# Order of side taps, gate evictions and ScalarE copies in a two-layer hybrid decoder kernel

## The chip, the cores and the metric

The kernel runs on the eight cores of one Trainium2 chip. Every core runs the same program on its own share of the sequence, and no core talks to another. The time is the device time of the slowest core, in microseconds (us). The engines are named as in the profile: PE (TensorE), PEld (its weight loads), DVE (VectorE), ACT (ScalarE), POOL (GpSimd), SP (SyncE, which here only issues DMAs).

## What is computed

Layer 0 is a convolution mixer, layer 1 is dilated attention over one shared set of keys and values; each layer ends with a gated embedding add. Cut to what matters:

```python
def mixer_a(u, w_in, conv_w, conv_b, ln_g, ln_b, w_out):
    a, b, z = jnp.split(u @ w_in, 3, axis=-1)          # 2048 channels each
    glu = a * jax.nn.sigmoid(b)
    y = causal_depthwise_conv(glu, conv_w)             # 31 taps
    y = jax.nn.silu(layernorm(y + conv_b, ln_g, ln_b))
    return (y * jax.nn.silu(z)) @ w_out

def mixer_b(u, w_in, q_g, w_out, k_sh, v_sh, pos):     # 16 heads of 64
    # per head: three groups (window, step) = (128,1), (512,4), (2048,16)
    q = rope_partial(rmsnorm(q_all[:, :, g], q_g[g]), pos)
    o, lse = dilated_attention(q, k_sh, v_sh, window // dil, dil)
    # groups merged by their softmax denominators, then
    return (o.reshape(B, S, ATTN_WIDTH) * jax.nn.silu(gate)) @ w_out
```

## The kernel before

Each core owns 128 queries and works out the 704 tokens that these need. Products with weights are made in three parts: a weight block `W_raw` (128x1024, one DMA from SP, three slots) is rounded by ACT into `W_hi` (`weights_hi`, L958), POOL subtracts and gets `W_lo` (`low`, L485), and PE multiplies both (`gemm`, L608). Four slots of `W_hi` and `W_lo` are in use in turn. The DMA of a block into `W_raw` waits until the `W_lo` of the block three places earlier is done.

**The convolution stage (up to about 477 us).** The 2048 channels run as 16 tiles c of 128. Each tile has a gemm b, a gemm a and a gate gemm z. DVE sums 23 of the 31 taps in PSUM (`convolve`, L1516, L1520). The eight side taps go another way: ACT makes a product for each (`side_products`, L1048), POOL adds them up in `part` (`add_products`, L518), and ACT copies the sum into the PSUM accumulator (`seed`, L1056), from which DVE goes on. The products are made in the stages `STAGES = ((1, 3), (3, 6), (6, SIDE))`. Two buffers hold the products, so ACT's product k waits for POOL's add k-2. For the LayerNorm, POOL also adds up each finished tile and its square (`add_channel`, L526 and L530; the square is made by ACT, `channel_square`, L1062).

Eleven z gemms (z5 to z15, the list `Z_LAST`) trail behind the last a gemm. They use two PSUM banks in turn, so z gemm i+2 can start only when ACT has evicted z gemm i (`z_out`, L1071: silu out of PSUM, then the `weights_hi` of the block four places on, then the store to DRAM). POOL's `low` for that block follows in POOL's own written order. In the gemm of z12 two small products (`mean_stat`, `square_stat`, L629) sum over the channels; they wait for POOL's last adds. DVE then starts the LayerNorm at L1531, once both products and ACT's two copies of the mean (L1140, L1141) are done.

**The attention stage (from about 866 us).** All engines run through 16 heads s = 0 to 15, two to a pair. In an even head ACT does the softmax exponential (`exps`, L1301), then `weights_hi` of two blocks (L958) for the queries of the pair after next, then `copy_turned(s - 1)` (L1308, the turned probabilities from PSUM), `gate_copy` (L1314), and two tiny steps on the query norms (L1282, L1288). In an odd head it does `query_copy` (L1292), `exps`, two `weights_hi`, `copy_turned`. Even heads up to s = 10 and odd heads up to s = 9 have such blocks. Behind each `W_hi` POOL makes its `W_lo`. PE in a pair: `scores` (L838) of the even head, `turn_probs` (L850), half of a `project` (L801), `scores` of the odd head, `turn_queries` (L827), `weigh_values` (L860, which waits for the two copies of the even head), `turn_probs`, and the other half of `project` (which waits for the two `W_lo` of the even head). DVE in a pair: the masked maxima of the even head (L1673, from PSUM), the query steps (L1640 to L1659), two adds on `prob` (L1682, L1687), a step of the key rotation, then the maxima of the odd head, again L1682 and L1687, two `gl` scalings (L1697), `oT` (L1706), and a rotation step (up to s = 9). Each engine's order is the written one; semaphores do the rest.

Of the kernel before, what the change touches and what calls it, by code (L numbers as in the profile page):

```python
# [30 lines left out]
CT = CH // P  # L31
PK = PLE // P
PAIRS = KT
# [31 lines left out]
STAGES = ((1, 3), (3, 6), (6, SIDE))  # L65
# [37 lines left out]
Z_LAST = [AT0["z", c] for c in range(CT - TRAIL, CT)]  # L103
# [66 lines left out]
def build(nc, xT, xkT, p0T, p1T, vecs_in, w_in, w1_in, cs_in, qcs_in, qgain_in, ident_in, blk_in, mask_in, out):  # L170
    z_dram = nc.dram_tensor("z_dram", (CT * P, NK), F32, kind="Internal").ap()

    with ExitStack() as ctx:
# [232 lines left out]
        def z_bank(i):  # L406
            return (GZ, GB)[(TRAIL - 1 - i) % 2]
# [5 lines left out]
        def vec(col):  # L413
            return vecs[:, col:col + 1]
# [68 lines left out]
        def _(pool):  # L483
# [26 lines left out]
            def add_products(c, lo, hi):  # L510
                for k in range(lo, hi):
                    g = c * (SIDE - 1) + k - 1
                    pool.wait_ge(prod_ready, g + 1)
                    if k == 1:
                        pool.wait_ge(part_first, c + 1)
                    else:
                        pool.wait_ge(part_add, g)
                    pool.tensor_tensor(part[:, c % 2, :], part[:, c % 2, :], prod[:, g % 2, :],  # L518
                                       ALU.add).then_inc(part_add, 1)

            def add_channel(c):

                pool.wait_ge(y_ready, 2 * (c + 1))
                if c:
                    pool.wait_ge(sum_add, c)
                pool.tensor_tensor(sum_y[:, :], sum_y[:, :], Y[:, c, :], ALU.add).then_inc(sum_add, 1)  # L526
                pool.wait_ge(sq_ready, c + 1)
                if c:
                    pool.wait_ge(sq_add, c)
                pool.tensor_tensor(sum_sq[:, :], sum_sq[:, :], R[:, :], ALU.add).then_inc(sq_add, 1)  # L530
# [4 lines left out]
            for c in range(CT):  # L535
                n = AT0["b", c] + PARTS
                if c == 1:
                    pool.wait_ge(w_split, max(DVE_LOW) + 1)
                if n not in DVE_LOW:
                    low(n)  # L540
                if c:
                    add_products(c - 1, *STAGES[2])
                if n + 1 not in DVE_LOW:
                    low(n + 1)
                add_products(c, *STAGES[0])
                for z in Z_WITH[c]:
                    low(z + PARTS)
                if c < CT - 1:
                    add_products(c, *STAGES[1])
                if c >= 2:  # L550
                    add_channel(c - 2)
            for i, n in enumerate(Z_LAST[:TRAIL - STATS_AT]):
                if i == TRAIL - STATS_AT - 1:
                    add_channel(CT - 1)
                low(n + PARTS)
                if i < 2:
                    add_products(CT - 1, *STAGES[1 + i])
                if i == 2:
                    add_channel(CT - 2)

            def center(c):
                pool.tensor_tensor(Y[:, c, :], Y[:, c, :], mean, ALU.subtract).then_inc(y_cent_pool, 1)
# [387 lines left out]
        def _(act):  # L950
# [92 lines left out]
            def side_products(c, lo, hi):  # L1043
                for k in range(lo, hi):
                    g = c * (SIDE - 1) + k - 1
                    if g >= 2:
                        act.wait_ge(part_add, g - 1)
                    act.activation(prod[:, g % 2, :], tap(c % 2, k), ACT.Copy,  # L1048
                                   scale=vec(V_CW + c * TAPS + k)).then_inc(prod_ready, 1)
# [39 lines left out]
            for c in range(1, CT):  # L1089
                n = AT0["b", c]  # L1090
                act.wait_ge(gemm_done, n + 1)
                if c:
                    act.wait_ge(glu_ready, 2 * c)
                tables(SIGMOID)
                act.activation(SIG[:, :], GB, ACT.Sigmoid).then_inc(sig_ready, 1)
                weights_hi(n + PARTS)
                if c:
                    if c == 1:
                        side_products(0, *STAGES[1])
                    side_products(c - 1, *STAGES[2])  # L1100
                    if 1 < c < CT - 1:
                        seed(c - 1)
                weights_hi(n + 1 + PARTS)
                if c == CT - 1:
                    z_out(Z_LAST[0], z_bank(0))
                    seed(c - 1)
                first_product(c)
                side_products(c, *STAGES[0])
                for z in Z_WITH[c]:
                    z_out(z, GZ)  # L1110
                if c >= 2:
                    channel_square(c - 2)
                if c < CT - 1:
                    side_products(c, *STAGES[1])
            for i, n in enumerate(Z_LAST[:TRAIL - STATS_AT]):
                if i == TRAIL - STATS_AT - 1:
                    channel_square(CT - 1)
                if i:
                    z_out(n, z_bank(i))
                if i < 2:  # L1120
                    side_products(CT - 1, *STAGES[1 + i])
                if i == 2:
                    seed(CT - 1)
                    channel_square(CT - 2)
# [146 lines left out]
            def query_weights_hi(s):  # L1271

                for j in range(2):
                    n = AT_KQ.get(("q", s // 2 + 2, s % 2 * 2 + j))
                    if n in ACT_HI:
                        weights_hi(n)

            def query_log(pair):
                act.wait_ge(q_sum, pair + 1)
                r = r6[:, pair % 3, :]  # L1280
                tables(LOG_EXP)
                act.activation(r, r, ACT.Ln, bias=eps_d[:, 1:2]).then_inc(q_log, 1)  # L1282

            def query_exp(pair):
                act.wait_ge(q_log, pair + 1)
                r = r6[:, pair % 3, :]
                tables(LOG_EXP)
                act.activation(r, r, ACT.Exp, scale=-0.5).then_inc(q_root, 1)  # L1288
# [57 lines left out]
            for s in range(HEADS):  # L1346
                pair, hh = s // 2, s % 2
                if hh == 0:
                    if pair + 1 < PAIRS:
                        query(pair + 1)  # L1350
                elif pair + 1 < PAIRS:
                    query_copy(pair + 1)
                exps(s)
                if s == 0:
                    act.wait_ge(hq_turned, 1)
                    act.activation(hq[:, :], bank(4, 2), ACT.Copy).then_inc(hq_ready, 1)
                query_weights_hi(s + 1)
                if s:
                    copy_turned(s - 1)
                if hh == 0 and pair >= 1:  # L1360
                    gate_copy(pair - 1)

                if hh == 0 and pair + 1 < PAIRS:
                    query_log(pair + 1)
                    query_exp(pair + 1)
            copy_turned(HEADS - 1)
            gate_copy(PAIRS - 1)

# [515 lines left out]
```

## Time and profile before

| | us |
|---|---|
| median of 3 runs | 1031.86 (1029.88 to 1036.92) |
| the profiled execution | 1030.07 |
| its span on the slowest core (core 3) | 1028.3 |

| engine, core 3 | busy us | share of the span |
|---|---|---|
| PE | 995.4 | 97% |
| DVE | 736.6 | 72% |
| POOL | 615.9 | 60% |
| ACT | 468.7 | 46% |

The shares are averages over stages with different limits. A row of the timeline shows the start, the duration, the engine, the line and operation, and in brackets how long the engine was idle before and what ended it.

### The profile page before, as it was taken

How to read it: one execution, taken by the hardware profiler on the slowest of the kernel's cores; microseconds unless marked ns; L12 is line 12 of the kernel's file. 1: busy time of each engine (PE TensorE's matmuls, PEld its weight loads, DVE VectorE, ACT ScalarE, POOL GpSimd, SP SyncE). 2: the span in 40 equal slices, each digit the busy share in tenths (PEclk: the TensorE clock that was granted, in tenths of full speed). 3: DMA queues.
4: the chain of work that ended last, by engine and by line, in shares of the span. 5: the costliest groups of instructions: out<-in, count | busy, mean ns of one | idle time of the engine just before them, and what ended most of it. 6: DMA issues, size and time to landing. Idle time of an engine off the chain costs nothing.

```text
span 1028.3 us, 12770 instructions; the slowest of 8 cores (1022.8 to 1028.3 us)
## 1 busy us (share of the span) xinstructions
PE 995.4 (97%) x4918; PEld 846.5 (82%) x4918; DVE 736.6 (72%) x881; ACT 468.7 (46%) x622; POOL 615.9 (60%) x345
## 2 busy tenths in 40 slices
PE   7999999999999999899899999999999999899998
PEld 6787888788788788899899999899778997566553
DVE  6986999999999999996994102867310587888631
ACT  7466555455556455435650002423212447666432
POOL 1058888888888888866875544545442365657100
PEclk8999999999999999999999999999999999999999
DMA  8312112112121121256782222122221224444461
GB/s 269 95 37 81 44 56 80 42 55 62 42 69 49 41 76 41 81 153 185 202 242 83 63 78 66 41 82 63 62 62 41 83 83 140 126 123 131 152 205 45
DMA packets 29004, 95.90 MB, mean 93 GB/s; under 512 B 3472, under 2 KB 3984, under 8 KB 28944
## 3 DMA queue, kind: packets, MB, share of 16 engines
q1 hardware_dynamic: 22752, 79.43, 25.9%
q10 hardware_dynamic: 6192, 15.67, 5.0%
q8 instruction: 39, 0.64, 0.3%
q14 instruction: 21, 0.17, 0.1%
HBM read 88.79 MB, written 6.29 MB: 92 GB/s over the span
## 4 chain that ended last, share of the span: by engine, by line
PE 46%; DVE 30%; POOL 11%; issue 8%; ACT 4%; DMA 1%; ACTq 0%; DVEq 0%; SPq 0%; POOLq 0%
PE psum L608 27%; DVE psum L1516 19%; PE psum L765 6%; POOL part L518 6%; POOL W_lo L485 3%; PE psum L878 3%; PE psum L801 2%; PE psum L860 2%; PE psum L838 2%; PE psum L629 1%; ACT W_hi L958 1%; DVE YR L1553 1%; DVE Y L1549 1%; DVE Y L1520 1%; DVE UK L1412 1%
## 5 line engine op out<-in xcount | busy, mean ns | idle before, releaser
L485 POOL TENSOR_TENSOR W_lo<-W_raw,W_hi 128x1024 fp32r<-128x1024 f32 x117 | 299.7, 2568 | 160.5 <-ACT W_hi L958 157.9
L608 PE MATMUL psum<-U,W_hi 128*128 128x512 f32 (+1 forms) x1536 | 382.1, 371 | 12.9 <-ACT TMP L1071 4.3
L1516 DVE SCALAR_TENSOR_TENSOR psum<-glu,vecs,psum 128x720 f32<-128x720 f32 x351 | 341.4, 973 | 19.6 <-issue 7.5
L608 PEld LDWEIGHTS psum<-U,W_hi 128*128 128x128 f32 x1536 | 279.8, 190 | 57.8 <-ACT TMP L1071 4.6
L518 POOL TENSOR_TENSOR part<-part,prod 128x720 f32<-128x720 f32 x112 | 195.8, 1748 | 61.5 <-ACT prod L1048 50.6
L608 PE MATMUL psum<-U,W_lo 128*128 128x512 f32 (+1 forms) x768 | 221.3, 370 | 0.0
L608 PEld LDWEIGHTS psum<-U,W_lo 128*128 128x128 f32 x768 | 142.1, 190 | 20.3
L608 PE MATMUL psum<-UK,W_hi 128*128 128x352 f32 x512 | 115.7, 328 | 7.7 <-DVE YR L1553 2.4
L1048 ACT ACTIVATE prod<-glu,vecs 128x720 f32<-128x720 f32 x112 | 97.5, 891 | 49.3 <-POOL part L518 49.3
L958 ACT ACTIVATE W_hi<-W_raw 128x1024 fp32r<-128x1024 f32 x91 | 94.2, 1048 | 8.1 <-DMA W_raw<-in_w 8.0
L608 PEld LDWEIGHTS psum<-UK,W_hi 128*128 128x128 f32 x512 | 88.3, 191 | 9.8 <-DVE YR L1553 3.2
L608 PE MATMUL psum<-UK,W_lo 128*128 128x352 f32 x384 | 93.5, 325 | 0.0
L494 POOL TENSOR_TENSOR zero<-zero 128x1 f32<-128x1 f32 x31 | 7.9, 256 | 119.5 <-PE psum L608 70.2
L608 PEld LDWEIGHTS psum<-UK,W_lo 128*128 128x128 f32 x384 | 67.6, 190 | 0.0
L1056 ACT ACTIVATE psum<-part 128x720 f32<-128x720 f32 x15 | 11.6, 776 | 114.7 <-DVE Y L1520 79.0
L608 PE MATMUL psum<-YR,W_hi 128*128 128x352 f32 x256 | 62.0, 323 | 0.0
L1582 DVE TENSOR_TENSOR H<-H,psum 128x704 f32<-128x704 f32 x8 | 7.0, 887 | 74.8 <-PE psum L608 74.6
L1623 DVE TENSOR_TENSOR k_square<-k_square,SIG 128x704 f32<-128x704 f32 x8 | 7.1, 892 | 55.1 <-ACT k_square L1324 55.1
L608 PEld LDWEIGHTS psum<-YR,W_hi 128*128 128x128 f32 x256 | 44.6, 189 | 0.0
L838 PE MATMUL psum<-keys,qT 64*128 64x384 f32 (+1 forms) x96 | 38.6, 535 | 0.0
L765 PE MATMUL psum<-W_hi,V_hi 128*128 128x512 f32 (+1 forms) x96 | 37.8, 394 | 0.0
L765 PE MATMUL psum<-W_hi,V_lo 128*128 128x512 f32 (+1 forms) x96 | 37.4, 390 | 0.0
(196 smaller groups left out, 1409.3 us busy)
## 6 DMA issues: line engine op xcount, KB each, us to landing
W_raw<-in_w SPq DMA_DIRECT2D x122, 512.0 KB, 3.7
W<-in_w SPq DMA_DIRECT2D x18, 512.0 KB, 5.8
z_dram<-TMP ACTq DMA_DIRECT2D x16, 352.0 KB, 3.7
XF<-in_xT SPq DMA_DIRECT2D x7, 512.0 KB, 12.0
H<-z_dram ACTq DMA_DIRECT2D x8, 352.0 KB, 8.0
H<-in_xkT ACTq DMA_DIRECT2D x8, 352.0 KB, 8.2
cos<-z_dram ACTq DMA_DIRECT2D x4, 352.0 KB, 4.4
sin<-z_dram ACTq DMA_DIRECT2D x4, 352.0 KB, 6.3
```

The costliest lines, as they stand in the source:

```text
L485: pool.tensor_tensor(W_lo[:, n % PARTS, :], W_raw[:, n % RAWS, :], W_hi[:, n % PARTS, :].bitcast(F32), ALU.subtract).then_inc(w_split, 1)
L518: pool.tensor_tensor(part[:, c % 2, :], part[:, c % 2, :], prod[:, g % 2, :], ALU.add).then_inc(part_add, 1)
L608: last = pe.matmul(acc[:, to:to + n_cols], w[:, n % PARTS, cols], xs, start=start and j == 0, stop=stop and j == 2)
L765: last = pe.matmul(bank(V_BANKS[t])[0:tn, :], x[:, k, t0:t0 + tn], w[:, n % PARTS, cols], start=k == 0 and j == 0, stop=k == KT - 1 and j ...
L801: last = pe.matmul(QP[pair % 2], x[:, k, :], w[:, n % PARTS, cols], start=k == 0 and i == 0, stop=k == KT - 1 and i == 2)
L838: pe.matmul(SC[g], qT[rows, pair % 2, g, :], ks, start=True, stop=True, skip_group_check=True).then_inc(sc_ready, 1)
L860: last = pe.matmul(PVO, v_tile(t)[0:tn, pair * P:(pair + 1) * P], probT[0:tn, :, t * P:(t + 1) * P], start=t == 0, stop=t == TILES - 1, sk ...
L878: last = pe.matmul(accs[h], x, W1[:, n % SLOTS1, h * BANK:(h + 1) * BANK], start=start, stop=stop, skip_group_check=True)
L958: act.activation(W_hi[:, n % PARTS, :], W_raw[:, n % RAWS, :], ACT.Copy).then_inc(w_hi_act, 1)
L1048: act.activation(prod[:, g % 2, :], tap(c % 2, k), ACT.Copy, scale=vec(V_CW + c * TAPS + k)).then_inc(prod_ready, 1)
L1056: act.activation(CONV, part[:, c % 2, :], ACT.Copy).then_inc(conv_seed, 1)
L1516: dve.scalar_tensor_tensor(out=CONV, in0=src, scalar=vec(V_CW + c * TAPS + j), in1=CONV, op0=ALU.mult, op1=ALU.add).then_inc(conv_step, 1)
```

## The change

Three orders change; no operation is added or removed.

- ACT, tile 15: the eviction of the second trailing gate gemm (`z_out(Z_LAST[1])`, z6) with its `weights_hi` and store comes ahead of the products of taps 3 to 5, and no longer behind them.
- POOL, tile 15: the adds of taps 3 to 7 come first; `add_channel(13)` moves behind them, and one `low` each stands behind taps 5 and 7.
- ACT, even heads: `copy_turned`, `gate_copy` and the two query norm steps come ahead of the two `weights_hi`.

```diff
@@ POOL, last tiles
-                if c < CT - 1:
-                    add_products(c, *STAGES[1])
-                if c >= 2:
+                add_products(c, *STAGES[1])
+                if 2 <= c < CT - 1:
                     add_channel(c - 2)
@@ POOL, trailing gates
                 low(n + PARTS)
-                if i < 2:
-                    add_products(CT - 1, *STAGES[1 + i])
-                if i == 2:
-                    add_channel(CT - 2)
+                if i == 0:
+                    add_products(CT - 1, *STAGES[2])
+                if i in (1, 2):
+                    add_channel(CT - 4 + i)
@@ ACT, last tiles
-                if c < CT - 1:
-                    side_products(c, *STAGES[1])
+                if c == CT - 1:
+                    z_out(Z_LAST[1], z_bank(1))
+                side_products(c, *STAGES[1])
@@ ACT, trailing gates
-                if i:
+                if i > 1:
                     z_out(n, z_bank(i))
-                if i < 2:
-                    side_products(CT - 1, *STAGES[1 + i])
+                if i == 1:
+                    side_products(CT - 1, *STAGES[2])
@@ ACT, heads
-                query_weights_hi(s + 1)
+                if hh:
+                    query_weights_hi(s + 1)
                 if s:
                     copy_turned(s - 1)
                 if hh == 0 and pair >= 1:
                     gate_copy(pair - 1)
-                if hh == 0 and pair + 1 < PAIRS:
-                    query_log(pair + 1)
-                    query_exp(pair + 1)
+                if hh == 0:
+                    if pair + 1 < PAIRS:
+                        query_log(pair + 1)
+                        query_exp(pair + 1)
+                    query_weights_hi(s + 1)
```

ACT at tile 15 before, from the second stage-0 product on: `prod` is a side product, `R` the square of tile 13, `TMP` a gate eviction.

```order
L1048 ACTIVATE prod<-glu,vecs 128x720 x2
L1062 ACTIVATE R<-Y 128x704
L1048 ACTIVATE prod<-glu,vecs 128x720 x3
L1071 ACTIVATE TMP<-psum 128x704
L958 ACTIVATE W_hi<-W_raw 128x1024
L1074 DMA z_dram<-TMP 128x704
L1048 ACTIVATE prod<-glu,vecs 128x720 x2
L1071 ACTIVATE TMP<-psum 128x704
```

The same place of the changed kernel:

```order
L1061 ACTIVATE R<-Y 128x704
L1070 ACTIVATE TMP<-psum 128x704
L957 ACTIVATE W_hi<-W_raw 128x1024
L1073 DMA z_dram<-TMP 128x704
L1047 ACTIVATE prod<-glu,vecs 128x720 x5
L1070 ACTIVATE TMP<-psum 128x704
```

The eviction, its weight copy and its store now stand ahead of five products in a row. POOL at the same place before: `part` is an add of side taps, `GLU` and `sum_sq` are the running sums for the LayerNorm.

```order
L518 TENSOR_TENSOR part<-part,prod 128x720 x2
L526 TENSOR_TENSOR GLU<-GLU,Y 128x704
L530 TENSOR_TENSOR sum_sq<-sum_sq,R 128x704
L485 TENSOR_TENSOR W_lo<-W_raw,W_hi 128x1024
L518 TENSOR_TENSOR part<-part,prod 128x720 x3
L485 TENSOR_TENSOR W_lo<-W_raw,W_hi 128x1024
L518 TENSOR_TENSOR part<-part,prod 128x720 x2
```

And of the changed kernel:

```order
L518 TENSOR_TENSOR part<-part,prod 128x720 x5
L485 TENSOR_TENSOR W_lo<-W_raw,W_hi 128x1024
L518 TENSOR_TENSOR part<-part,prod 128x720 x2
L485 TENSOR_TENSOR W_lo<-W_raw,W_hi 128x1024
L526 TENSOR_TENSOR GLU<-GLU,Y 128x704
L530 TENSOR_TENSOR sum_sq<-sum_sq,R 128x704
```

The sums of tile 13 moved behind the second weight part. ACT in an even head before, from its exponential to that of the odd head:

```order
L1301 ACTIVATE prob,small<-prob,small 128x1280
L958 ACTIVATE W_hi<-W_raw 128x1024 x2
L1308 ACTIVATE probT<-psum 128x768
L1314 ACTIVATE glT<-psum 128x128
L1282 ACTIVATE r_77<-r_77,eps_d 128x6
L1288 ACTIVATE r_77<-r_77 128x6
L1292 ACTIVATE qT<-psum 128x384
```

And of the changed kernel:

```order
L1308 ACTIVATE probT<-psum 128x768
L1314 ACTIVATE glT<-psum 128x128
L1282 ACTIVATE r_77<-r_77,eps_d 128x6
L1288 ACTIVATE r_77<-r_77 128x6
L957 ACTIVATE W_hi<-W_raw 128x1024 x2
L1292 ACTIVATE qT<-psum 128x384
```

The two weight copies moved behind four short steps. The orders of PE, DVE and SP are unchanged.

## Rows read from the trace of the kernel before

**Rows 1.** Cores: span and granted clock, two of the eight.

```profile
core 1: 1026.9 us, clock 0.991
core 3: 1028.3 us, clock 0.987
```

**Rows 2.** Timeline of ACT, tile 15, third product: start, duration, operation, idle before.

```profile
434.34 0.90 ACT L1048 ACTIVATE prod<-glu,vecs 128x720 f32<-128x720 f32 x1 [6.42 <-POOL part L518]
```

**Rows 3.** Timeline of PE: first of the gates z5, of z8, and the mean product.

```profile
408.64 0.80 PE L608 MATMUL psum<-U,W_hi 128*128 128x352 f32 x4
...
435.93 1.54 PE L608 MATMUL psum<-U,W_hi 128*128 128x352 f32 x4 [4.33 <-ACT TMP L1071]
...
472.43 1.34 PE L629 MATMUL psum<-GLU,ones_c 128*128 128x352 f32 x4
```

**Rows 4.** Timeline of POOL: the last add of squares.

```profile
469.85 1.71 POOL L530 TENSOR_TENSOR sum_sq<-sum_sq,R 128x704 f32<-128x704 f32 x1
```

**Rows 5.** Timeline of DVE: end of the convolution, start of the LayerNorm.

```profile
467.03 1.07 DVE L1520 SCALAR_TENSOR_TENSOR Y<-glu,vecs,psum 128x512 f32<-128x512 f32 x2
...
477.11 0.89 DVE L1531 TENSOR_TENSOR R<-psum,part 128x704 f32<-128x704 f32 x1 [9.00 <-ACT part L1141]
```

**Rows 6.** Timeline of ACT: the gate eviction ahead of the LayerNorm.

```profile
469.72 0.76 ACT L1071 ACTIVATE TMP<-psum 128x704 f32<-128x704 f32 x1 [0.79 <-PE psum L608]
```

**Rows 7.** Waits of DVE and of PE, 875.5 to 961 us: total, times, longest.

```profile
DVE prob L1682 <- ACT prob L1301: 7.6, 5, 1.5
...
PE psum L860 <- ACT probT L1308: 2.7, 2, 1.7
PE psum L860 <- ACT glT L1314: 1.5, 1, 1.5
```

**Rows 8.** Timeline of ACT, heads 6 and 7.

```profile
921.39 1.36 ACT L1301 ACTIVATE prob<-prob,small 128x1280 f32<-128x1280 f32 x1 [4.17 <-DVE small L1673]
...
924.64 0.79 ACT L1308 ACTIVATE probT<-psum 128x768 f32<-128x768 f32 x1
...
925.81 0.21 ACT L1288 ACTIVATE r<-r 128x6 f32<-128x6 f32 x1
...
930.51 1.06 ACT L958 ACTIVATE W_hi<-W_raw 128x1024 fp32r<-128x1024 f32 x1 [1.07 <-DMA W_raw<-in_w]
```

**Rows 9.** Timeline of POOL in the heads 2, 3, 6, 7 and 10.

```profile
890.54 4.67 POOL L485 TENSOR_TENSOR W_lo<-W_raw,W_hi 128x1024 fp32r<-128x1024 f32 x2 [5.70 <-ACT W_hi L958]
896.24 4.71 POOL L485 TENSOR_TENSOR W_lo<-W_raw,W_hi 128x1024 fp32r<-128x1024 f32 x2 [1.04 <-ACT W_hi L958]
...
923.87 5.33 POOL L485 TENSOR_TENSOR W_lo<-W_raw,W_hi 128x1024 fp32r<-128x1024 f32 x2 [6.47 <-ACT W_hi L958]
929.52 4.84 POOL L485 TENSOR_TENSOR W_lo<-W_raw,W_hi 128x1024 fp32r<-128x1024 f32 x2 [0.32 <-ACT W_hi L958]
...
958.18 4.66 POOL L485 TENSOR_TENSOR W_lo<-W_raw,W_hi 128x1024 fp32r<-128x1024 f32 x2 [6.63 <-ACT W_hi L958]
```

**Rows 10.** Timeline of DVE in the heads 3, 7 and 12.

```profile
895.25 0.56 DVE L1682 TENSOR_TENSOR prob<-prob 128x384 f32<-128x384 f32 x1 [1.52 <-ACT prob L1301]
...
928.52 1.08 DVE L1682 TENSOR_TENSOR prob<-prob 128x384 f32<-128x384 f32 x1 [1.52 <-ACT prob L1301]
...
929.64 2.47 DVE L1687 TENSOR_TENSOR prob<-prob 128x192 f32<-128x192 f32 x1
932.03 2.54 DVE L1697 TENSOR_SCALAR gl<-sg,linv 128x64 f32<-128x64 f32 x2
...
969.31 0.62 DVE L1673 CUSTOM_DVE_ANT_0 prob<-psum,masks,r 128x384 f32<-128x384 f32 x1 [3.96 <-PE psum L838]
```

**Rows 11.** Timeline of PE, head 11 (values, scores of head 12).

```profile
960.00 4.08 PE L860 MATMUL psum<-probT,v_many 128*128 128x256 f32 x10 [1.65 <-ACT probT L1308]
```

**Rows 12.** Timeline of ACT on core 1: exponentials of heads 10 and 12.

```profile
956.01 1.37 ACT L1301 ACTIVATE prob<-prob,small 128x1280 f32<-128x1280 f32 x1 [3.03 <-DVE small L1673]
...
970.41 1.36 ACT L1301 ACTIVATE prob<-prob,small 128x1280 f32<-128x1280 f32 x1 [2.00 <-DVE small L1673]
```

## The prediction

> **What bounds the kernel now.** I read the cores first. Core 3 sets the time at 1028.3 us; core 1, at 1026.9, is the other one that matters below [rows 1]. Then the timelines around the two places that the change touches.
>
> *Tile 15.* ACT makes the third side product of tile 15 only at 434.34, after 6.42 us of waiting for POOL, which was busy with the sums of tile 13 and a weight part [rows 2]. The eviction of gate z6 stands behind that product, and PE needs its bank for z8. So PE is idle for 4.33 us until 435.93, and its first four products then take 1.54 us where they took 0.80 at z5: it is back at half its clock [rows 3]. From 408.64 to 431.60 PE did 24 k-steps, 0.957 us each. From 435.93 to the mean product at 472.43 it did 35, in 36.5 us; at 0.957 they are 33.5. The gap therefore costs PE 4.3 + 3.0 = 7.3 us. But PE isn't what the next stage waits for alone. DVE ends the convolution of tile 15 at 468.10 and starts the LayerNorm at 477.11, released by ACT [rows 5].
>
> *Heads.* From 875.5 to 961 us the only entry of note among DVE's waits is for the exponential of each odd head, five times 1.5 us; PE waits 4.2 us for the two copies, in three of the five pairs [rows 7]. So DVE bounds heads 1 to 10, at 17.2 us a pair: the exponential of head 6 starts at 921.39 [rows 8], POOL's pair 2.48 later, and head 10's is then 2.48 ahead of 958.18 [rows 9], at 955.7; head 2's, by the same count from 890.54, is at 888.06, so the pair behind it took 16.1. And part of its "work" is a stall. In head 7 the add L1687 (192 columns) takes 2.47 us and the two gl scalings 2.54 [rows 10], while POOL runs two weight parts from 929.52 to 934.36 [rows 9]. They end when POOL's instructions end. In head 3 the add L1682 takes 0.56 [rows 10]: it starts at 895.25, just after POOL's pair ended at 895.21 [rows 9]. In head 7 the same add starts 0.7 before POOL's pair ends, and takes 1.08.
>
> **The change, term by term.**
>
> *1. Tile 15 on ACT and POOL: +0.3 us (ends -0.9 and +1.6).* PE ends z6 at 408.64 + 16 x 0.957 = 423.95, and ACT, after one square of 0.8, evicts it at about 424.8. The bank is free before PE asks at 431.6, so the gap goes, and with it the half-clock stretch. What could come up in its place: ACT copies a weight block (1.05) and makes products again from 426.5; POOL adds taps 3 to 5 by 432.8 (1.8 each) and then does the weight part of z9 in 2.4, by 435.2; PE wants it at 431.6 + 7.7 = 439.3. The eviction of z8 stands behind the seed of tile 15, as before, and that waits for DVE's tile 14, which ends a tile's 24.2 us before 468.10, at 443.9. Seed, square and eviction of 0.8 each make 446.3, and PE wants that bank at 447. Both hold, the second barely. PE thus reaches the mean product 7.3 us sooner, at 465.1. There it finds nothing: DVE's tile 15 still ends at 468.10, since DVE is the one engine that isn't moved, and POOL's last sum ends as the square sum starts, at 469.85 [rows 4]. PE is now idle for 4.8 us here, more than the 4.33 that cost it its clock before. From the mean product to the LayerNorm it took 477.11 - 472.43 = 4.7 us, of which some 4.4 are PE's. Counted from 469.9 that is 474.4 at full clock, 478.7 at half clock throughout, and 477.4 if it again loses 3.0. ACT for its part evicted z11 0.79 us after it was free, waiting for PE [rows 6]; that wait goes, so ACT's copies end at 476.2 rather than 477.0. The LayerNorm starts at the later of the two: 476.2 at best, 478.7 at worst. I take 477.4, by the row nearest to it, the first gap. The stall isn't removed, it moves 33 us on.
>
> By the Trainium skill ("TensorE: Matmul & The Clock Gate", HAM oscillation) a PE that waits between bursts falls back to half clock, and half of the throttled time is the penalty. That speaks against booking the 3.0 us as won while a wait of the same size appears elsewhere. The trace agrees as far as it goes: 1.54 us against 0.80 behind a gap of 4.33.
>
> *2. Copies first, heads 0 to 8: +4.5 us (ends -7 and +12).* In an even head the four short steps take 924.64 to 926.02, 1.4 us [rows 8], and the weight copies now start that much later, and POOL with them. The steps themselves come 1.9 us sooner, which PE likes and DVE doesn't need. In head 6 POOL's pair took 5.33 us instead of 4.66, as at its start DVE's rotation step was in the way [rows 9]; 1.4 us later that step is over. So the pair ends at 923.87 + 1.4 + 4.66 = 929.9, 0.7 later than the 929.2 of before. The odd head's exponential hasn't moved, so L1682 starts at 928.5 as before and stalls to 929.9. The next pair's `W_hi` is long ready, POOL goes straight on, and L1687 and gl each wait for one POOL instruction, as now. DVE left gl 5.4 us after the end of POOL's first pair (932.03 + 2.54 = 934.57), and does so again: +0.7. The same holds for heads 4 and 8. In head 0 only two of the four steps exist: +0.6. In head 2 there is no rotation add in the way; POOL's pair ends 1.4 later, at 896.6, and L1682, which now just misses it, stalls. Before, POOL's second pair ran 896.24 to 900.95 [rows 9] and the last DVE step of the head ended some 0.8 behind. Then 896.6 + 5.4 = 902.0, plus 1.5 for `oT` and the rotation step, is 903.5 against 901.7: +1.8. Sum 3 x 0.7 + 0.6 + 1.8 = 4.5.
>
> By the Trainium skill ("SBUF — State Buffer", Who interferes with whom) DVE and GpSimd share a port pair as an exclusive lock, and a DVE instruction with two SBUF inputs blocks fully against a GpSimd one that reads SBUF. It speaks against pushing POOL's work to where DVE has such adds. By it a later POOL pair costs DVE its whole delay; by rows 10 alone I would get the same 0.7.
>
> *3. Head 10: -2.4 us on core 3, -0.7 on core 1.* Here PE is the bound: DVE waits 3.96 us for the scores of head 12, until 969.31 [rows 10]. PE stood 1.65 us before the value products at 960.00, then ran ten of them in 4.08 us [rows 11]. With the copies first they start near 958.4. What ends last is then POOL: its pair ends at 958.18 + 1.4 + 4.66 = 964.3 [rows 9], the second half of `project` behind it takes 1.4, and the scores start at 965.8 where they started at 968.2. On core 1, whose exponentials of heads 10 and 12 are 14.4 us apart [rows 12], the same chain gives 13.7. From there on PE bounds, and the rest shifts as a whole.
>
> **Sum.** Core 3: 1028.3 + 0.3 + 4.5 - 2.4 = 1030.7. Core 1: 1026.9 + 0.3 + 4.5 - 0.7 = 1031.0. The slowest core goes from 1028.3 to 1031.0, +2.7. The profiled execution took 1030.07, which gives 1032.8; the median of the runs shown is 1.8 above it, which gives 1034.6. I say 1033.5.
>
> **The rivals.**
>
> *A. POOL gets out of step and DVE slips through (faster, 1025).* The load of the fourth block of a pair waits for the first `W_lo`, and ACT already waits 1.07 us for it [rows 8]. If that load comes so late that POOL is idle when DVE reaches gl, DVE saves one POOL instruction of 2.35 in each of the heads 1 to 9: 5 x (0.7 - 2.35) = -8, with terms 1 and 3 about 1025. I get the fourth `W_hi` 0.3 us before POOL asks for it, so it is near. Against it: if the load shifts by 0.7, so does everything else.
>
> *B. PE counts after all (faster, below 1021).* If PE's waits of 4.2 us and its half-clock stretches in the heads, and the 7.3 of tile 15, all came back, it would be 15 or so: 1015. Against it: DVE's waits [rows 7].
>
> *C. One more POOL instruction in DVE's way (slower, 1044).* L1682 now always waits. If the next weight part gets ahead of L1682, and not behind it, DVE waits 2.35 more per pair, 11.8 in five: 1044. It decides wherever POOL's next instruction is ready when the pair ends, which is so now in each of them.
>
> *D. No change (1031).* If DVE's stalls end where POOL's second pair ends, and that is set by the load and not by the first pair, term 2 is nil and terms 1 and 3 leave -1 or so.
>
> **How the numbers follow.** My forecast, +1 to +6: 0.47. D: 0.22. A: 0.17. C: 0.10. B: 0.04. The range 1023 to 1041 holds the forecast, D and most of A; the likeliest case's own range is 1031 to 1037. About 1% (10 us) is what a measurement of this kernel can tell from no change. Faster by more: B and the tail of A, 0.05. Slower by more: C, mostly, 0.07. Within: 0.88.
>
> **What would show it.** Term 1: PE without a gap between 431 and 436, a new one of 4 to 5 us ahead of the mean product, and L1531 within 476.2 to 478.7. Term 2: exponentials of even heads 17.8 to 17.9 us apart from head 2 to 10; L1682 of head 3 stalled. If they are 15 to 16 apart, A; if above 19, C; if unchanged, D. Term 3: the exponentials of heads 10 and 12 13.7 apart on every core. I am wrong if DVE shows waits for PE in heads 1 to 9, or if the LayerNorm starts before 476.

## The result and the profile after

The changed kernel takes 1033.86 us (median of 21 runs, 1032.49 at the lowest), the kernel before beside it 1030.23 (21 runs, 1029.28 at the lowest). The ratio is 1.0029, with an interval from 1.0015 to 1.0043: 3 us more by the ratio, 3.6 by the medians, 0.3%. The profiled execution took 1032.66; 1032.8 was forecast for it. In the changed kernel ACT's lines 958 and above in these stages carry a number one lower, DVE's one two higher.

Cores of the changed kernel, span and granted clock, against [rows 1]:

```profile
core 1: 1030.9 us, clock 0.992
core 3: 1026.4 us, clock 0.994
```

Core 1 now sets the time, 4.0 us above its 1026.9. All rows of the changed kernel below are core 1's. Its first exponential of the heads starts at 871.72 (871.63 before), so its 4 us arise in the heads. The cores start the heads between 868.2 and 871.7, as they did before (867.7 to 871.6); core 3 happens to be early this time, by 3 us, which is why it is no longer the slowest. Which core starts late varies from execution to execution by as much as the change is worth, so the mean over the eight cores says more: their spans grow by 3.2 us, of which the start of the heads has +0.3, heads 0 to 10 +3.6, head 10 to 12 -1.2 and head 12 to 14 +0.4.

**Tile 15.** PE's timeline, then ACT's, DVE's and POOL's, against [rows 2 to 6]:

```profile
435.59 0.80 PE L607 MATMUL psum<-U,W_hi 128*128 128x352 f32 x4
...
470.36 2.69 PE L628 MATMUL psum<-GLU,ones_c 128*128 128x352 f32 x4 [5.17 <-POOL GLU L526]
...
476.09 1.35 PE L628 MATMUL psum<-sum_sq,ones_c 128*128 128x352 f32 x4
```

```profile
425.02 0.74 ACT L1070 ACTIVATE TMP<-psum 128x704 f32<-128x704 f32 x1
...
445.82 0.74 ACT L1070 ACTIVATE TMP<-psum 128x704 f32<-128x704 f32 x1
...
471.38 3.28 ACTq L1130 DMA_DIRECT2D H<-z_dram  x4
...
476.64 0.75 ACT L1141 ACTIVATE part<-psum 128x704 f32<-128x704 f32 x1
```

```profile
477.49 0.89 DVE L1533 TENSOR_TENSOR R<-psum,part 128x704 f32<-128x704 f32 x1 [9.02 <-PE psum L628]
```

```profile
470.18 1.67 POOL L530 TENSOR_TENSOR sum_sq<-sum_sq,R 128x704 f32<-128x704 f32 x1
```

Gate z6 is evicted at 425.02 and z8 at 445.82, and PE's 4.33 us before z8 are gone: where it came out of them at half clock before, it now runs four products in 0.80. PE now stands 5.17 us ahead of the mean product, and comes out of it at half clock: 2.69 us where the same four products took 1.34 [rows 3]. The LayerNorm starts at 477.49, 9.02 us after DVE ended the convolution (row above); before it was 9.00 on core 3 [rows 5] and 8.86 on core 1, whose row was

```profile
478.89 0.89 DVE L1531 TENSOR_TENSOR R<-psum,part 128x704 f32<-128x704 f32 x1 [8.86 <-ACT part L1141]
```

So core 1 reached its LayerNorm 1.4 us sooner in this execution, with an earlier end of its convolution, and yet its heads start no sooner: the stages between took 1.5 us more. Over the eight cores the LayerNorm starts at 477.3 in the mean, 477.2 before. Both things it waits for end together: PE's product of squares at 477.44, ACT's second copy at 477.39.

**Heads.** POOL's weight parts, DVE in head 3, and the waits of 875.5 to 961 us, against [rows 7, 9, 10]:

```profile
892.48 9.78 POOL L485 TENSOR_TENSOR W_lo<-W_raw,W_hi 128x1024 fp32r<-128x1024 f32 x4 [7.15 <-ACT W_hi L957]
910.18 9.79 POOL L485 TENSOR_TENSOR W_lo<-W_raw,W_hi 128x1024 fp32r<-128x1024 f32 x4 [7.92 <-ACT W_hi L957]
```

```profile
895.88 1.71 DVE L1684 TENSOR_TENSOR prob<-prob 128x384 f32<-128x384 f32 x1 [1.52 <-ACT prob L1301]
897.52 0.15 DVE L1687 RECIPROCAL linv<-small 128x1 f32<-128x1 f32 x1
897.63 2.42 DVE L1689 TENSOR_TENSOR prob<-prob 128x192 f32<-128x192 f32 x1
899.98 2.50 DVE L1699 TENSOR_SCALAR gl<-sg,linv 128x64 f32<-128x64 f32 x2
```

```profile
ACT W_hi L957 <- DMA W_raw<-in_w: 8.0, 5, 1.8
DVE prob L1684 <- ACT prob L1301: 7.6, 5, 1.5
...
PE psum L868 <- DVE oT L1708: 4.4, 4, 1.1
PE psum L800 <- POOL W_lo L485: 3.4, 5, 0.7
```

POOL now runs the four parts of a pair of heads in one go. The first add of head 3 takes 1.71 us where it took 0.56, and the second add and the gl scalings still last as long as one POOL part each. PE's waits for the copies are gone; it waits for `oT` and for `W_lo`, both of which come later. DVE's waits for an exponential are what they were.

ACT's exponentials of the heads 2, 4, 10 and 12, against [rows 8, 12]:

```profile
888.71 1.36 ACT L1301 ACTIVATE prob<-prob,small 128x1280 f32<-128x1280 f32 x1 [4.13 <-DVE small L1675]
...
906.41 1.36 ACT L1301 ACTIVATE prob<-prob,small 128x1280 f32<-128x1280 f32 x1 [4.78 <-DVE small L1675]
...
959.63 1.36 ACT L1301 ACTIVATE prob<-prob,small 128x1280 f32<-128x1280 f32 x1 [4.85 <-DVE small L1675]
...
973.31 1.36 ACT L1301 ACTIVATE prob<-prob,small 128x1280 f32<-128x1280 f32 x1 [2.00 <-DVE small L1675]
```

From head to head, taken from the starts of these rows in each trace (us from one even exponential to the next):

| | 0 to 2 | 2 to 4 | 4 to 6 | 6 to 8 | 8 to 10 | 10 to 12 | 12 to 14 |
|---|---|---|---|---|---|---|---|
| before, core 1 | 16.67 | 16.13 | 17.20 | 17.26 | 17.12 | 14.40 | 13.96 |
| after, core 1 | 16.99 | 17.70 | 17.70 | 17.79 | 17.73 | 13.68 | 15.02 |

From head 0 to head 10 the eight cores took 84.2 to 84.4 us before and 87.9 to 88.0 after. Of the last interval PE's timeline and the chain of work that ended last tell more:

```profile
972.93 1.88 PE L877 MATMUL psum<-W,oT 128*128 128x512 f32 x4
975.63 1.10 PE L877 MATMUL psum<-W,oT 128*128 128x512 f32 x2 [0.82 <-DMA W<-in_w]
```

```profile
963.39 2.38 POOL W_lo L485
965.78 2.35 POOLq L173
...
968.14 0.33 SPq L477
...
968.52 6.98 DMA W<-in_w
```

In head 12 PE begins the output projection, and here it stands 0.82 us for one of its first weight blocks. SP may load that block only when the last `W_lo` is done, which is now at 968.13, 8.5 us behind the exponential of head 10; before it was 7.1 behind it [rows 9]. The load takes 7 us. The wait shows as a row on three of the eight cores (1, 4 and 6). On core 1 the six products from 972.93 on take 3.80 us from first to last, on the cores 3, 5 and 7 they take 2.74; the 1.06 between is what its last interval has more (15.02 for 13.96).

In head 10 the cores differed before, and PE's value products of head 11 show why. Cores 2 and 4 of the kernel before:

```profile
956.63 4.05 PE L860 MATMUL psum<-probT,v_many 128*128 128x256 f32 x10 [1.62 <-ACT probT L1308]
```

```profile
956.24 2.40 PE L860 MATMUL psum<-probT,v_many 128*128 128x256 f32 x10 [1.62 <-ACT probT L1308]
```

Behind the same gap of 1.62 us PE ran the ten products in 4.05 us on one core and in 2.40 on the other. Core 3 was like core 2 (4.08, [rows 11], granted clock 0.55 from 960 to 962), the other five like core 4. That is the difference between 16.1 and 14.4 us from head 10 to 12. In the changed kernel the gap is gone, and all eight take 13.7.

### The profile page after: what moved, and what is told of

It is laid out like the page before. It is cut to its first block, busy times and chain, and to the rows that moved or that the text cites. A ratio compares the mean times of both kernels' runs of the same rounds, so it can differ in the third digit from the quotient of the medians.

```text
span 1030.9 us, 12770 instructions; the slowest of 8 cores (1026.3 to 1030.9 us)
## 1 busy us (share of the span) xinstructions
PE 991.5 (96%) x4918; PEld 840.9 (82%) x4918; DVE 741.5 (72%) x881; ACT 467.5 (45%) x622; POOL 615.5 (60%) x345
## 4 chain that ended last, share of the span: by engine, by line
PE 38%; DVE 31%; POOL 15%; issue 9%; ACT 4%; DMA 2%; POOLq 0%; SPq 0%; DVEq 0%; ACTq 0%
PE psum L607 23%; DVE psum L1518 19%; POOL part L518 7%; POOL W_lo L485 6%; PE psum L764 6%; PE psum L877 3%; PE psum L800 2%; PE psum L628 2%; ACT W_hi L957 1%; DVE gl L1699 1%; PE psum L837 1%; DMA W_raw<-in_w 1%; DVE Y L1551 1%; DVE Y L1522 1%; DVE Y L1545 1%
## 5 line engine op out<-in xcount | busy, mean ns | idle before, releaser
L1301 ACT ACTIVATE prob<-prob,small 128x1280 f32<-128x1280 f32 x16 | 21.8, 1363 | 37.5 <-DVE small L1675 37.3
```

Source lines behind the costliest of these rows:

```text
L1301: act.activation(prob[:, s % 2, :], prob[:, s % 2, :], ACT.Exp, bias=low, scale=-1.0, accum_out=small[:, 8 + s % 2:9 + s % 2]).then_inc(p_ ...
```

## The experiments

Ten kernels were run in three groups, each group on one chip. On the chips of the first two groups cores 6 and 7 ran part of the convolution stage at a lower clock, with the kernel before as well, so there I read the cores 0 to 5, and the distances between heads on all of them.

**tile15_only**: the tile-15 part of the change on POOL and ACT (all of it but the last hunk), with the heads left alone.

> Only the two edits at tile 15; the heads keep the order of before. Theory (the stall moves to the mean product, DVE's convolution and the chain behind it bound): +0.3 us, within -0.5 and +1; PE has no gap between 431 and 436, one of 4 to 5 us ahead of the mean product, and the LayerNorm (L1531 before) starts near 477. Rival (PE is what counts, and its 7.3 us come back): -5 to -7 us, the LayerNorm near 471.

The ratio to the kernel before is 1.0014 (0.9973 to 1.0055). PE, ACT and DVE of core 1:

```profile
469.88 2.68 PE L628 MATMUL psum<-GLU,ones_c 128*128 128x352 f32 x4 [5.20 <-POOL GLU L526]
```

```profile
470.90 2.36 ACTq L1130 DMA_DIRECT2D H<-z_dram  x4
...
475.24 0.75 ACT L1141 ACTIVATE part<-psum 128x704 f32<-128x704 f32 x1
```

```profile
477.14 0.89 DVE L1531 TENSOR_TENSOR R<-psum,part 128x704 f32<-128x704 f32 x1 [9.15 <-PE psum L628]
```

The same gap and the same half clock. The LayerNorm starts at 476.1 to 477.1 on cores 0 to 5, and the heads run as before. Here ACT is done at 475.99, 1.1 us ahead of PE: alone, PE at half clock holds the start. In the mean of the cores 0 to 5 the LayerNorm starts at 476.6; in the three kernels below that ran on the same chip with tile 15 as before it is 476.4 to 476.8. The tile-15 part is worth nothing, and costs nothing, as far as these starts show (the ratio alone leaves room from -3 to +6 us).

**heads_only**: the last hunk alone.

> Only the edit in the even heads; tile 15 keeps the order of before. Theory (POOL's weight parts now meet DVE's adds in the odd heads): +2.5 to +3 us, exponentials of even heads 17.7 us apart from head 2 to head 10 where they were 17.2, and 13.7 from head 10 to 12. Rival (the loss is at tile 15): no change or a gain of 1 to 2 us.

The ratio is 1.0028 (1.0008 to 1.0047). Heads 0 to 10 take 87.9 us on every core, as in the full change, and 13.7 from 10 to 12. The loss is this hunk's.

**head10_only**: copies ahead of the weights in head 10 alone.

```diff
-                query_weights_hi(s + 1)
+                if s != HEADS - 6:
+                    query_weights_hi(s + 1)
...
+                    if s == HEADS - 6:
+                        query_weights_hi(s + 1)
```

> The new order of ACT in head 10 alone, all else as before. Theory (only there PE bounds, so only there the earlier copies are worth anything): 13.7 us from the exponential of head 10 to that of head 12 where it was 14.4 on most cores and 16.1 on two, all earlier distances as before; the time falls by 0.7 to 2 us, less up to 1 us that PE then waits for the first output weights. Rival (the order is the same good or bad in every head): a loss of about 0.6 us.

The ratio is 0.9977 (0.9940 to 1.0014), not told from no change. Heads 0 to 10 take 84.2 to 84.3 as before; the interval from 10 to 12 falls from 14.4 (on some cores 16.07) to 13.66 to 14.26, and that from 12 to 14 is 13.96 to 14.31, on core 7 15.49, where PE waits 1.05 us for an output weight block. The gain in head 10 is real, and on core 7 it is lost again at the output weights.

**weights_early**: the other way round. ACT copies the two weights for the even head's slot ahead of the even exponential, and those of the odd head at the end of the even head.

```diff
                         query(pair + 1)
+                    if s:
+                        query_weights_hi(s + 1)
...
-                query_weights_hi(s + 1)
+                if s == 0:
+                    query_weights_hi(s + 1)
...
                     query_exp(pair + 1)
+                if hh == 0:
+                    query_weights_hi(s + 2)
```

> The other direction: in even heads from 2 on, the two weight copies come ahead of the exponential (behind the query steps), and the two of the odd head move to the end of the even head; all else as before. Theory (what costs is POOL's weight part meeting DVE's adds and scalings; earlier parts lie beside DVE's maxima from PSUM): the distance of even exponentials falls below 17.2, to about 15.7 to 16.5, and the time by 3 to 8 us. Rival (POOL costs DVE nothing, the distance is DVE's own work or ACT's copies): no gain, or a loss, since the copies for PE come later.

The ratio is 0.9946 (0.9929 to 0.9963), the first version faster than both kernels. The exponentials aren't even, though: intervals of 13.9 us stand beside some of 18.6. Core 1 in such a one, POOL, DVE and ACT:

```profile
902.07 9.79 POOL L485 TENSOR_TENSOR W_lo<-W_raw,W_hi 128x1024 fp32r<-128x1024 f32 x4 [4.80 <-ACT W_hi L958]
```

```profile
897.99 0.41 DVE L1702 TENSOR_SCALAR gl<-sg,linv 128x64 f32<-128x64 f32 x2
...
904.58 2.64 DVE L1687 TENSOR_TENSOR prob<-prob 128x384 f32<-128x384 f32 x1
...
907.25 2.40 DVE L1692 TENSOR_TENSOR prob<-prob 128x192 f32<-128x192 f32 x1
909.57 3.03 DVE L1746 TENSOR_TENSOR keys<-keys,shuf 128x704 f32<-128x704 f32 x1
```

Four POOL parts in a row again, this time in the even head, and three DVE operations in turn wait for the end of one part each. (The first of the DVE rows is gl without POOL beside it.) Where the parts come in two pairs with a gap of 1 to 3 us, DVE gets through with far less (its first adds take 0.6 to 1.7 us). So what matters is how POOL's parts fall on DVE's adds, not how early they are.

But an interval of 18.6 isn't 18.6 us of time. PE's value products on the same core:

```profile
908.28 2.32 PE L860 MATMUL psum<-probT,v_many 128*128 128x256 f32 x10
924.16 2.32 PE L860 MATMUL psum<-probT,v_many 128*128 128x256 f32 x10
```

They are 15.88 apart, and the ones before, at 893.02, another 15.26: the exponentials had run ahead, and the row of four parts eats that lead, at a cost of some 0.6 us to PE. On the other cores too these products are 15.25 to 15.9 apart.

**short_low_before and short_low_after**: both kernels with POOL's weight part cut to 256 of 1024 columns in the heads. Three quarters of `W_lo` are left out there.

```diff
-                pool.tensor_tensor(W_lo[:, n % PARTS, :], W_raw[:, n % RAWS, :], ...
+                cut = S // 4 if n >= AT_KQ["q", 2, 2] else S
+                pool.tensor_tensor(W_lo[:, n % PARTS, 0:cut], W_raw[:, n % RAWS, 0:cut], ...
```

> The kernel before, but from the heads on GpSimd's weight remainder covers only the first 256 of 1024 columns (three quarters of W_lo are left out there). It is the partner of short_low_after. Theory (VectorE's adds stall behind GpSimd's weight parts, and that is where the changed kernel's +3.5 us of heads 0 to 10 come from): with parts of about 0.6 us no add takes over 1.1 us, the even exponentials are 13.7 to 15 us apart instead of 16.1 to 17.2, and the time falls by 10 to 17 us. Rival (the heads are set by the order on ACT alone): the distances stay at 16 to 17.2.

> The changed kernel with the same short weight remainder (three quarters of W_lo left out in the heads). Theory: without long GpSimd parts the copies-first order costs nothing, the even exponentials from head 0 to head 10 are no further apart than in short_low_before, sum within 1 us, and perhaps 0.3 to 0.7 a pair nearer, as PE gets its probT sooner. Rival (the order costs VectorE or ACT something by itself): still 2 to 4 us longer over heads 0 to 10 than in short_low_before, 0.5 a pair.

Beside a kernel before of 1081.70 us they take 1069.23 and 1065.40, set by cores 6 and 7. From head 0 to head 10 cores 2 to 7 of the first take 73.5 us and all eight of the second 73.5 too: 12.6, 15.1, then 15.25 a pair. (On cores 0 and 1 of the first the granted clock was 0.81 here, and a pair took 17.9.) DVE's first adds of the even and odd heads, core 3, as a group with the shortest, median and longest in ns, of the first kernel and of the second:

```profile
L1683 DVE TENSOR_TENSOR prob<-prob x6: 547/554/559, 892.5 to 928.9; 128x384 f32<-128x384 f32 x6
```

```profile
L1685 DVE TENSOR_TENSOR prob<-prob x5: 548/557/559, 891.2 to 921.7; 128x384 f32<-128x384 f32 x5
```

No add stalls, and the order on ACT then makes no difference to the 0.1 us: without the stalls the 3.6 us of the change don't arise. In a pair of the second kernel PE is busy from end to end (columns: length, then busy time of PE, PEld, DVE, ACT and POOL with their instructions, granted clock, DMA share, GB/s):

```profile
895.37:910.62 15.25, 15.25 (x66) 10.15 (x65) 11.25 (x30) 10.64 (x18) 2.93 (x4) 1.00 0.37 140
```

So without the stalls PE is the next bound; that a pair took 17.9 us where its clock was 0.81 says the same. What the order might cost ACT by itself could hide behind PE here, but it has no share in the 3.6 us if the stalls account for them, and the rows say that they do (term 2 below). Against PE's 15.25, the stalls cost 1.95 us a pair before (17.2) and 2.45 after (17.7).

**loads_before and loads_stats_tile15**: what holds the LayerNorm back. In the first, ACT's loads of z stand no longer ahead of its copies of the mean. The second has this, the tile-15 part of the change, and PE's two small products behind its last gate pieces.

```diff
                 if i == TRAIL - STATS_AT - 1:
+                    z_load(0)
+                    z_load(1)
                     channel_square(CT - 1)
...
-            z_load(0)
-            z_load(1)
-            act.wait_ge(y_ready, 2 * CT)
-            for c in range(2, Z_BUFS):
-                z_load(c)
...
-            stats = {2: mean_stat, 4: square_stat}
+            stats = {6: mean_stat, 7: square_stat}
```

(`stats` is changed in the second kernel alone; the other four loads stand in twos behind the mean copies and the inverse root.)

> The kernel before with one thing moved on ACT in tile 15: the first two loads of z stand ahead of the last square, two behind the mean copies, two behind the inverse root (they stood between the last eviction and the mean copies). Theory (both PE's mean product and ACT's copies end at about 477): ACT's queue is freed but PE gets to its mean product at 472.4 as before, LayerNorm start within 476 to 477.5, time within 1.5 us of the kernel before. Rival (the loads on ACT alone set the start): LayerNorm starts at 474 to 475, time 2 to 3 us shorter.

> loads_before, plus the tile-15 half of the change, plus PE's mean and square products asked for after its last gate pieces (6 and 7 instead of 2 and 4) so that PE doesn't stand idle before them. Theory (the gap of tile 15 is worth its 3 to 4 us once neither PE's clock nor ACT's loads stand behind it): PE's mean product starts at 469.9 or sooner at full clock, LayerNorm at 472.5 to 474.5, time 2 to 4 us under loads_before. Rival (VectorE's last sums or POOL's square sum at 469.9 to 471.6 and the products behind it set the start anyway): LayerNorm at 475.5 to 477, time within 1.5 us of loads_before.

PE and DVE of core 1, first of loads_before, then of loads_stats_tile15:

```profile
471.34 1.35 PE L629 MATMUL psum<-GLU,ones_c 128*128 128x352 f32 x4
...
474.46 1.35 PE L629 MATMUL psum<-sum_sq,ones_c 128*128 128x352 f32 x4
```

```profile
475.85 0.89 DVE L1533 TENSOR_TENSOR R<-psum,part 128x704 f32<-128x704 f32 x1 [8.36 <-PE psum L629]
```

```profile
469.71 1.42 PE L628 MATMUL psum<-GLU,ones_c 128*128 128x352 f32 x4 [1.40 <-POOL GLU L526]
...
471.95 1.35 PE L628 MATMUL psum<-sum_sq,ones_c 128*128 128x352 f32 x4
```

```profile
473.33 0.89 DVE L1533 TENSOR_TENSOR R<-psum,part 128x704 f32<-128x704 f32 x1 [5.52 <-PE psum L628]
```

With ACT out of the way alone, PE's products still hold the start, on all of cores 0 to 5: 475.3 to 477.2 on cores 0 to 3 and 5, and 479.6 on core 4. (476 to 477.5 was expected; three cores are up to 0.7 us sooner, core 4 is later.) With all three it is 473.1 to 474.0 on cores 0 to 5. PE's gap is 1.40 us instead of 5.17, and it keeps its clock. What of this is owed to the tile-15 part isn't shown: loads and late products without it weren't run. It is likely to be needed, since in loads_before PE comes to the mean product only at 471.34, at its early place, and the later place would add to that. The first exponential of the heads comes 2.7 us sooner in the mean of cores 0 to 5 (867.4 against 870.1), and their mean span is 1023.5 against 1026.6. The time of the whole program says nothing here, since cores 6 and 7 set it (1080.23 and 1082.08).

**weights_apart**: weights_early mended at its two faults. In heads 0 and 1 nothing is moved, and the second copy for the odd head's slot stands behind the odd exponential.

```diff
                         query(pair + 1)
+                    if s:
+                        query_weights_hi(s + 1)
...
-                query_weights_hi(s + 1)
+                if s < 2:
+                    query_weights_hi(s + 1)
+                elif hh:
+                    query_weights_hi(s + 1, 1)
...
+                if s and hh == 0:
+                    query_weights_hi(s + 2, 0)
```

> The kernel before, with ACT's weight copies of the heads spread: from head 2 on, both copies for an even head's slot stand ahead of its exponential, the first of an odd head's slot at the end of the even head, the second behind the odd exponential. weights_early had both of the latter at the end of the even head, and lost some 5 us wherever four GpSimd parts then ran in a row under VectorE's adds (pairs of 18.6 us beside pairs of 13.9), and 3 to 4 us in head 1 to a late load. Theory (what counts is that no GpSimd part runs while VectorE makes the adds of an odd head and the gl scalings): pairs of 13.9 to 15.3 from head 2 to head 10, head 0 to 2 as before at 16.7, time 6 to 11 us under the kernel before. Rival (GpSimd's second pair of parts meets the odd head's adds anyway, as its last part starts later by one): pairs of 16 to 17.2, time within 2 us of the kernel before.

It takes 1023.09 us where the kernel before takes 1030.72 beside it, 7.6 us less; the ratio is 0.990 (0.9842 to 0.9957). Five cores run heads 0 to 10 in 76.5 us, with 14.7 to 15.1 a pair from head 2 on. PE is busy throughout, and its value products are 15.25 apart, its own pace: it is the bound now, and the exponentials gain a little lead on it. DVE of core 1 in an odd head, and POOL around it:

```profile
912.59 0.56 DVE L1689 TENSOR_TENSOR prob<-prob 128x384 f32<-128x384 f32 x1 [1.53 <-ACT prob L1301]
...
913.18 0.36 DVE L1694 TENSOR_TENSOR prob<-prob 128x192 f32<-128x192 f32 x1
913.46 2.54 DVE L1704 TENSOR_SCALAR gl<-sg,linv 128x64 f32<-128x64 f32 x2
```

```profile
908.80 2.35 POOL L485 TENSOR_TENSOR W_lo<-W_raw,W_hi 128x1024 fp32r<-128x1024 f32 x1 [1.68 <-ACT W_hi L958]
913.59 2.36 POOL L485 TENSOR_TENSOR W_lo<-W_raw,W_hi 128x1024 fp32r<-128x1024 f32 x1 [2.44 <-ACT W_hi L958]
```

Both adds run free between two POOL parts, and only gl still stalls. Three cores are slower, with 18.9 in head 0, and core 4 with 18.2 in head 4 too, where two DVE operations lasted 2.10 and 3.04 us (PE's value products there are 16.0 apart). The three in head 0 are those where one more POOL part falls on DVE: in head 1 the rotation add behind gl takes 3.14 us on them and 0.88 on the other five. The expected distances held on five cores, not on all. The expectation had weights_early lose some 5 us at each row of four parts; PE's products above put that at 0.6.

**all_parts**: weights_apart and loads_stats_tile15 together.

> weights_apart together with loads_stats_tile15: the tile-15 half of the change, ACT's z loads moved out of the way of the mean copies, PE's mean and square products behind its last gate pieces. If the two savings are in series, as stretches 500 us apart should be, the time is that of weights_apart less 2 to 3.5 us, with the LayerNorm at 473 to 474 on the cores whose gates start on time. Rival (the all-to-all exchange or the later stages absorb an earlier LayerNorm): within 1 us of weights_apart.

1021.58 us, a ratio of 0.9899 (0.9848 to 0.9950). The LayerNorm starts at 473.8 to 474.1 on all eight cores (475.7 to 477.8 in weights_apart), and the heads start 1.8 us sooner in the mean of cores 0 to 5 (6 and 7 started late in this execution). The median is 1.5 lower, short of the 2 to 3.5 expected and over the 1 of the rival; beside these intervals it is not shown for the whole time. Its median is the lowest of all versions.

## Why the prediction held, step by step

The time was forecast at 1033.5 us and came to 1033.86, but two of its terms missed, in opposite directions. For core 1 the steps gave +0.3, +4.5 and -0.7; measured are +0.1 at the start of the heads, +3.5, and -0.7 and +1.1 in heads 10 and 12. Core 3, forecast at 1030.7, came to 1026.4: it started the heads 3.0 us earlier than before, and saved 2.4 in head 10 as the step said.

So part of the nearness is luck. A core's start of the heads moves by up to 3 us between these two executions, and the +0.1 of core 1 is such a chance: 1.4 us gained up to the LayerNorm, as its convolution ended sooner, and 1.5 lost behind it, where the program is unchanged. The forecast of the median stands on three runs of the kernel before, 1031.86; the 21 gave 1030.23. Against its own base it said +1.6, measured are +3.6. The sum of the steps, +2.7 for the slowest core, is the fairer measure: 2.6 between the slowest cores, 3.2 in the mean of the eight.

*Term 1, tile 15: right in its size and its path, but for one step.* The gap ahead of z8 went, the evictions fell at 425.02 and 445.82 (424.8 and 446.3 forecast), a gap of 5.17 us (4.8) came up ahead of the mean product and cost PE its clock, and the LayerNorm started at 477.49, on core 3, whose rows the forecast used, at 477.37 (477.4). The step that was off, without effect: ACT's copies were to end at 476.2, and ended at 477.39, as ACT took 3.28 us to issue four loads. In tile15_only this took 2.36 and the copies ended at 475.99. tile15_only shows that the part is worth nothing. loads_before and loads_stats_tile15 bear out the reason: with ACT's loads gone alone PE still holds the start, and with the second gap gone too the LayerNorm moves, by 3.2 us in the mean.

*Term 2, heads 0 to 8: the mechanism was right, the size too large: +3.5 for +4.5.* The step that was mis-sized is the shift of POOL's start, with what it saves. POOL's first part starts 3.77 us behind the even exponential, 1.29 later than the 2.48 of [rows 8, 9]; I had 1.4, the time of the four small steps. And its four parts take 9.78 us in one go, where the two pairs with their gap took 5.33 + 0.32 + 4.84 = 10.49 [rows 9]; I had counted 0.67 of these 0.71 us. DVE leaves gl with POOL's last part, so the cost of a pair is 1.29 - 0.71 = 0.58, measured 0.5 to 0.6 in heads 4 to 8, for 0.7. Head 2 cost 1.57 for 1.8, head 0 0.32 for 0.6. The intervals of 17.7 to 17.8 lie just under the 17.8 to 17.9 that I named. That it is DVE's stall behind POOL, and not the order itself, is what the two short_low kernels say.

*Term 3, head 10: right as far as it went.* 13.65 to 13.68 us on every core, 13.7 forecast. But the sum had "from there on PE bounds, and the rest shifts as a whole", and this is the step that failed: the last `W_lo` ends 1.4 us later behind its exponential, SP issues the first output weights behind it, and PE, which comes sooner, waits for one of them in head 12. On core 1 the interval from 12 to 14 was 1.06 us longer, which turns the term's -0.7 into +0.3; on the eight cores it was 0 to 1.06, 0.4 in the mean. I had counted POOL's delay for `project` and not for the queue of SP. In head10_only the interval is 1.5 us longer on one core and 0.35 on another, and as before on the rest.

*The rivals.* A (POOL out of step, 1025) and C (one more POOL part, 1044) would have shown 15 to 16 or above 19 us a pair. Neither came, since POOL had no gap left for DVE to slip into; weights_early later had intervals of 13.9 and of 18.6 in one kernel. B (PE counts) fell: with its waits for the copies gone PE only waits for other things. It bounds only once the stalls are gone, at 15.25. D (no change) fell with 87.9 us against 84.3.

## What to carry to other kernels

Where a fast engine is held up by another's long operations, look at where these fall on its critical operations, before moving anything for the sake of a third engine: here the same four weight parts cost 2.45 us a pair over PE's pace when they fell in one row on an odd head's adds and nothing on five cores when spread out, and that was worth some 8 us of 1031. A gap removed from an engine that isn't the last to arrive comes back at its next meeting point, with its clock penalty; here the start moved only when what else was waited for there went too. Where two engines take turns in leading, time a stage by the one that bounds it: by its exponentials weights_early had pairs of 18.6 us, by PE's products 15.9 at most. And when the end of a chain moves, follow every DMA that is issued behind it, into the next stage too.

## What the runs showed of the hardware

Two small scalings of 128x64 (gl) take 0.41 us together when POOL is idle and 2.5 when a POOL part runs, as much as an add of two tensors; in heads 1 and 5 of the kernel before they take 4.7, one part for each of the two; a reciprocal of 128x1 and the maxima read from PSUM take 0.15 and 0.6 to 0.8 whether POOL runs or not. With POOL's parts back to back, each DVE add on two tensors in SBUF, and gl's pair of scalings, lasted in the rows above until the end of the running part (the last one in weights_early 0.7 us beyond), three in a row in weights_early, and none had to let two parts pass.

By the Trainium skill ("SBUF — State Buffer", Who interferes with whom) a scaling can enter a mode in which it too needs the port pair that it shares with GpSimd, and whichever of the two issues second waits for the other's whole instruction. The 2.5 us agree.

In the gates PE ran at half clock (1.2 GHz) behind gaps of 4.33, 5.17 and 5.20 us: the granted clock was 0.50 from 470.36 to 473 in the changed kernel. It ran at full clock (2.4 GHz) behind the gap of 1.40. That isn't a safe length: in the heads of the kernel before, the clock fell behind 1.62 and 1.65 us on cores 2 and 3 and not behind 1.62 on core 4, and on core 3 it also fell behind one of 1.07 (ten value products at 925.69 in 4.08 us, granted clock 0.56 from there to 929).
